# Top-k rounds ahead of the early expert dots, more dots inside the attention steps, and other buffers for half-row gathers

## The diff under test

- VectorE: of the 32 rounds of `best`, 2 become 6 and 2 become 4 inside the early tokens' chain; one is left between the two early routings, and the mask of chosen keys follows. 12 early dots stand ahead of the attention (24 before), 20 inside its steps, 2 or 3 each (1 each before), ahead of `keep_turned`.
- The keys of the stick-breaking heads are stored tile by tile. The half-row gathers use 21 buffers in a new order, three more than before: one in the room of the causal mask, two in the room of those keys, and 10 gathers for `early_y` (8 before) are placed in the attention steps.
- The keys of the routing are loaded in step 5 of 8; the first half of the output weights is loaded in four parts, two of them during attention.
- Output side: `early_y` runs over tiles 8 to 24 behind the output product (8 to 16 before), the rest behind `spread(1)`; the load of q3 and the product `last_queries` stand later; ScalarE's copies follow the new order.
- TensorE: three and four pieces of projection are put ahead of `early_out(0)` and `early_out(1)`, 9 instead of 14 ahead of `early_query(1)`.

```diff
@@ -71,15 +71,20 @@
 DVE_STEPS = ("masked0", "masked1", "logits", "m", "prob", "probT", "part2", "part0", "part3", "product", "merged", "y_scaled", "x1", "h2",
-             "eid0", "eid1", "chosen", "oT_zeroed", "weights", "end_scaled", "end_x1")
-DOTS_AHEAD = 24
-EARLY_Y_AT = (8, 16, 24, 32)
+             "eid0", "chosen", "eid1", "oT_zeroed", "weights", "end_scaled", "end_x1")
+DOTS_AHEAD = 12
+DOTS_AT = (2, 2, 3, 3, 3, 3, 2, 2)
+EARLY_Y_AT = (8, 24, 32)
 GROUPS = OWN // EARLY - 1
...
 FIRST_BUFS = 6
-LAST_FIRST_BUFS = (0, 1, 2, 3, 5, 0, 1, 2)
-SECOND_BUFS = (6, 7, 8, 9, 3, 0, 1, 2, 10, 11, 12, 13, 14, 15, 16, 17)
+LAST_FIRST_BUFS = (5, 0, 1)
+SECOND_BUFS = (6, 7, 8, 9, 18, 2, 19, 20, 3, 0, 1, 10, 11, 12, 13, 14, 15, 16, 17, 4, 6, 7, 8, 9, 2, 3, 0, 1, 10, 11, 12, 13)
+EARLY_IN_STEP = ((17, 18, 32, 33), (34, 35, 36, 37), (19, 20, 21, 38), (22, 23, 24, 39), (25, 26, 27, 40), (28, 29, 30),
+                 (31, 41))
+EARLY_SIGNALS = tuple(f"row_in{b}" for b in range(16)) + ("row_in5", "ada_in0", "ada_in1", "ada_half_in0", "ada_half_in1")
+ROW_SIGNALS = (6, 7, 8, 9, 10, 0, 1, 2, 3, 4, 5)
 EARLY_END = (56, 60, 64, 68)
@@ -183,13 +188,13 @@
     kv = lambda a, n: kv_room[:, a:a + n]
-    k_sbT = kv(0, 4 * D).rearrange("p (j t) -> p j t", j=4)
+    k_sbT = kv(0, 4 * D).rearrange("p (t j c) -> p j t c", t=NT, j=4)
     v_sb = kv(4 * D, 4 * D).rearrange("p (t f) -> p t f", t=NT)
...
 
-    krot = kv(0, NT * 6 * HD).rearrange("p (t g d f) -> p t g d f", t=NT, g=3, d=2)
+    krot = kv(D, NT * 6 * HD).rearrange("p (t g d f) -> p t g d f", t=NT, g=3, d=2)
     SQ_BUFS = 6
@@ -212,7 +217,7 @@
     early_rows = [ring[1][:, u * D:(u + 1) * D] for u in range(4)] + [hr(KC * T, D), x_own] + [
-        ring[2][:, u * D:(u + 1) * D] for u in range(4)] + [hr(u * D, D) for u in range(8)]
+        ring[2][:, u * D:(u + 1) * D] for u in range(4)] + [hr(u * D, D) for u in range(8)] + [causal[:, 0:D], kv(3 * D, D), kv(2 * D, D)]
     last_chunk = kv(8 * D, CHUNK)
...
@@ -308,28 +313,25 @@
 
-        if t < DOTS_AHEAD:
+        if t < 16:
             return t % FIRST_BUFS
-        return LAST_FIRST_BUFS[t - DOTS_AHEAD] if t < ETILES else SECOND_BUFS[(t - ETILES) % len(SECOND_BUFS)]
-
-    last_use = lambda t: max(i for i in range(t) if early_buffer(i) == early_buffer(t))
-
-    def early_signal(t):
-
-        b = early_buffer(t)
-        return b if b < 16 else b - 12
-
-    early_row_sem = lambda t: sem(f"row_in{early_signal(t)}")
+        return LAST_FIRST_BUFS[(t - 16) % 3] if t < ETILES else SECOND_BUFS[t - ETILES]
+
+    last_use = lambda t: max([i for i in range(t) if early_buffer(i) == early_buffer(t)], default=None)
+    early_signal = lambda t: EARLY_SIGNALS[early_buffer(t)]
 
...
 
-        eng.wait_ge(early_row_sem(t), 16 * (sum(early_signal(i) == early_signal(t) for i in range(t)) + 1))
-
-    early_uses = [sum(early_signal(t) == b for t in range(2 * ETILES)) for b in range(ROWBUFS)]
+        name = early_signal(t)
+        before = {"ada_in": DVE_PIECES // 2, "ada_half_in": ADA_PIECES - DVE_PIECES, "row_in": 0}[name.rstrip("0123456789")]
+        eng.wait_ge(sem(name), 16 * (before + sum(early_signal(i) == name for i in range(t)) + 1))
+
+    row_signal = lambda j: f"row_in{ROW_SIGNALS[j % ROWBUFS]}"
 
...
 
-        eng.wait_ge(sem(f"row_in{j % ROWBUFS}"), 16 * (early_uses[j % ROWBUFS] + j // ROWBUFS + 1))
+        before = sum(early_signal(t) == row_signal(j) for t in range(2 * ETILES))
+        eng.wait_ge(sem(row_signal(j)), 16 * (before + j // ROWBUFS + 1))
 
@@ -424,18 +426,28 @@
             load("up1", I["w_up"][1])
+            def out_part(k):
+
+                sp.dma_start(last_chunk[:, k * D:(k + 1) * D], I["w_out"][0][:, k * D:(k + 1) * D]).then_inc(sem("slot_in4"), 16)
+
+            for hb in range(2):
+                sp.wait_ge(sem(f"sb_done{hb}"), 3)
+            out_part(0)
+            for hb in range(2):
+                sp.wait_ge(sem(f"sb_done{hb}"), 7)
+            out_part(1)
             sp.wait_ge(sem("early_dot_done"), ETILES)
+            out_part(3)
             sp.dma_start(x_own, I["x_own"]).then_inc(sem("x_own_in"), 16)
             sp.wait_ge(sem("sa_done"), NT // 2)
-            load("out0", I["w_out"][0])
+            out_part(2)
             sp.wait_ge(sem("up_half_done"), 2)
...
             load("q0", I["w_query"][0])
-            sp.wait_ge(sem("out_first_done"), 1)
-            load("q3", I["w_query"][3])
             sp.wait_ge(sem("y_half_done"), 2)
             load("q1", I["w_query"][1])
+            load("q3", I["w_query"][3])
             sp.wait_ge(sem("qp_done"), 3)
...
@@ -790,7 +802,7 @@
                         e = slice(hb * HD, (hb + 1) * HD)
-                        last = pe.matmul(ps[:, hb, j * w_q:(j + 1) * w_q], k_sbT[e, j, s * P:(s + 1) * P],
+                        last = pe.matmul(ps[:, hb, j * w_q:(j + 1) * w_q], k_sbT[e, j, s, :],
                                          q_T["sb"][e, j * P + q0:(j + 1) * P], start=(j == 0), stop=False,
@@ -853,7 +865,9 @@
             pe.wait_ge(*early_act("mergedT"))
+            fill(3)
             early_out(0)
+            fill(4)
             early_out(1)
@@ -874,7 +888,7 @@
             early_route_scores(0)
-            fill(14)
+            fill(9)
             early_query(1)
...
@@ -1076,12 +1090,11 @@
             spread(2)
-            last_queries()
             spread(3)
...
                 scores(c)
-            early_y(EARLY_Y_AT[2], EARLY_Y_AT[3])
-            pe.wait_ge(sem("h2T_ready"), 3 + GROUPS)
+            last_queries()
+            pe.wait_ge(sem("h2T_ready"), 2 + GROUPS)
 
...
@@ -1239,10 +1252,10 @@
             keep_gate(1, 1)
-            scale_half(9)
             for g, src in ((0, 3), (1, 2)):
...
                 act.copy(q_saT[g], bank(src)).then_inc(sem("qT_ready"), 1)
+            scale_half(9)
 
...
@@ -1436,14 +1449,13 @@
             keep_h2(2)
-            act.wait_ge(sem("h2T_done"), 5)
-            act.copy(last_qT, bank(5)).then_inc(sem("h2T_ready"), 1)
             keep_h2(3)
+            pick_exp(EROUND)
+            keep_shares(0)
             for c in range(1, SCORES_FIRST):
                 keep_scores(c)
-                if c == 1:
-                    pick_exp(EROUND)
-                    keep_shares(0)
+            act.wait_ge(sem("h2T_done"), 3 + GROUPS)
+            act.copy(last_qT, bank(5)).then_inc(sem("h2T_ready"), 1)
             for j in range(NTILES):
@@ -1693,7 +1705,7 @@
             dve.tensor_tensor(e_merged, e_product[:, 0:QUART], e_product[:, QUART:HALF], ALU.add).then_inc(sem("early_dve"), 1)
-            best(2)
+            best(6)
             dve.wait_ge(*early_act("y_squared"))
@@ -1704,7 +1716,7 @@
             dve.scalar_tensor_tensor(e_h2, e_h2, e_norm[1][:, 1:2], e_parts(1), ALU.mult, ALU.add).then_inc(sem("early_dve"), 1)
-            best(2)
+            best(4)
 
@@ -1802,16 +1814,12 @@
             early_route(0)
-            best(3)
-            early_route(1)
-            early_dots(0, 8)
-            best(2)
-            early_dots(8, 16)
-            best(TOPK // 8 - 30)
+            best(TOPK // 8 - 31)
             order(dve.tensor_scalar(work[:], work[:], TAKEN, NEG, ALU.not_equal, ALU.mult))
             dve.tensor_tensor(work[:], work[:], causal[:], ALU.add).then_inc(sem("early_dve"), 1)
+            early_route(1)
+            early_dots(0, DOTS_AHEAD)
             dve.wait_ge(*early_dve("chosen"))
-            early_dots(16, DOTS_AHEAD)
 
@@ -1853,14 +1861,18 @@
                     scale_prob(0)
+                    mask_scores(1)
+                elif n == 1:
+                    scale_prob(1)
                 if n + 1 < NT:
                     smallest(n + 1)
+                dots_done = DOTS_AHEAD + sum(DOTS_AT[:n])
+                early_dots(dots_done, dots_done + DOTS_AT[n])
                 keep_turned(n)
-                if n + 1 < NT:
+                if 0 < n < NT - 1:
                     if n + 1 < MASKED:
...
                     scale_prob(n + 1)
-                early_dots(DOTS_AHEAD + n, DOTS_AHEAD + n + 1)
             dve.memset(oT_sb.rearrange("p (j q) -> p j q", j=HB)[:, :, 0:EARLY], 0.0).then_inc(sem("early_dve"), 1)
...
@@ -2015,30 +2027,34 @@
 
+                used = last_use(t)
                 if t % PK == 0 and t < ETILES:
...
                     pool.wait_ge(*early_pe("s1"))
-                elif FIRST_BUFS <= t < ETILES:
-                    pool.wait_ge(sem("early_dot_done"), last_use(t) + 1)
                 elif t == ETILES:
                     pool.wait_ge(sem("vsb_done"), NT)
-                elif ETILES + 4 <= t < ETILES + 8:
-                    pool.wait_ge(sem("early_dot_done"), last_use(t) + 1)
-                elif t == ETILES + 8:
+                elif early_buffer(t) == 18:
+                    pool.wait_ge(*early_dve("chosen"))
+                elif early_buffer(t) in (19, 20):
+                    for hb in range(2):
```

(49 more changed lines are left out.)

## The computation

```python
def token_mixer(h, positions, w_in, w_up_sb, w_up_sa, w_out):
    ...
    o_sb = stick_breaking_attention(heads(q_sb, N_HEADS_SB), heads(k_sb, N_HEADS_SB), heads(v_sb, N_HEADS_SB))
    ...
    # k_sel = 256 causal keys per query, chosen by the indexer's scores
    o_sa = dsa_attention(q_sa, k_sa, heads(v_sa, N_KV_SA), q_ix, k_ix, w_ix)
    y_sb = o_sb.reshape(B, T, W_SB) @ w_up_sb
    y_sa = o_sa @ w_up_sa
    merged = jax.nn.sigmoid(gate_sb) * y_sb + jax.nn.sigmoid(gate_sa) * y_sa
    return merged @ w_out

def peer_ffn(h, w_query, sub_keys, expert_in, expert_out):
    ...
    s = jnp.einsum('nhpd,hpkd->nhpk', q, sub_keys)          # 8 heads, 2 x 128 keys
    sv, si = lax.top_k(s, PEER_TOPK)                        # 16 of each half, then 16 of 256 pairs
    ...
        a = jnp.einsum('cd,chkd->chk', xc, expert_in[ec])   # 128 experts per token
        act = gc.astype(xc.dtype) * jax.nn.gelu(a, approximate=False)
        return jnp.einsum('chk,chkd->cd', act, expert_out[ec])
```

## The kernel as it stood

| | before |
|---|---|
| time, median of 3 runs | 825.27 us (824.58 to 827.41) |
| profiled execution, its time / span of the slowest core | 824.34 us / 822.5 us |
| spans of the 8 cores | 804.7 to 822.5 us |
| busy: TensorE / VectorE / ScalarE / GpSimd | 77% / 63% / 27% / 31% |
| DMA over the span | 224.31 MB, mean 273 GB/s |
| expert gathers (software queue) | 153.63 MB, 57.6% of the 16 engines' span |
| one top-k round on VectorE: find 8 / replace 8 | 1.23 / 1.21 us |
| one early dot on VectorE | 1.22 us |

### Its profile

How to read it: one execution, slowest core, us unless ns; L and a number is a source line. 1 busy time by engine, 2 the same in 40 slices (tenths; PEclk the granted TensorE clock), 3 DMA queues, 4 the chain that set the end, 5 groups by cost and what they waited for, 6 DMA issues and landing times.

```text
span 822.5 us, 8034 instructions; the slowest of 8 cores (804.7 to 822.5 us)
## 1 busy us (share of the span) xinstructions
PE 630.1 (77%) x2774; PEld 298.4 (36%) x2774; DVE 516.3 (63%) x1189; ACT 222.1 (27%) x545; POOL 252.2 (31%) x240
## 2 busy tenths in 40 slices
PE   3898998999997999358999388666767647383764
PEld 3844753454443444146654056313122101010111
DVE  5526668889552678946641225848586777867644
ACT  1236525233221111026631113303030312132002
POOL 0100352535100025524353211452524334261510
PEclk9999998888877899759999679797989898887999
DMA  8999696973779598744269998999999999999994
GB/s 262 325 336 324 173 284 184 251 247 86 227 226 308 214 285 283 246 139 134 90 180 337 321 329 316 298 338 329 339 333 339 334 334 339 340 326 333 337 336 145
DMA packets 36218, 224.31 MB, mean 273 GB/s; under 512 B 4625, under 2 KB 5009, under 8 KB 18641
## 3 DMA queue, kind: packets, MB, share of 16 engines
q0 software_dynamic: 27072, 153.63, 57.6%
q1 hardware_dynamic: 9104, 70.16, 26.0%
q10 hardware_dynamic: 2, 0.02, 0.0%
HBM read 223.27 MB, written 0.52 MB: 272 GB/s over the span
## 4 chain that ended last, share of the span: by engine, by line
PE 41%; DMA 31%; DVE 16%; issue 6%; ACT 3%; POOL 2%; SPq 0%; DVEq 0%; POOLq 0%; ACTq 0%
DMA h_room<-in_experts,eid 14%; DMA ring<-in_experts,eid 9%; PE ps L544 7%; PE ps L516 7%; PE ps L1093 5%; PE ps L578 3%; DMA ring<-in_w_ada_cols 3%; PE ps L554 3%; DMA kv_room<-in_experts,eid 2%; DMA ring<-in_w_out 2%; DVE eid L1744 2%; DVE ring L1801 1%; PE ps L894 1%; POOL h_room L2034 1%; PE ps L697 1%
## 5 line engine op out<-in xcount | busy, mean ns | idle before, releaser
L1093 PE MATMUL ps<-h_room 128*32 128x512 f32 x144 | 68.6, 689 | 54.1 <-DVE h_room L1939 54.1
L2034 POOL DMA_INDIRECT ring<-in_experts,eid x39 | 38.1, 978 | 139.0 <-PE ps L544 78.0
L1093 PE MATMUL ps<-kv_room,h_room 128*32 128x512 f32 x108 | 54.3, 644 | 32.3 <-DVE h_room L1939 32.3
L1093 PE MATMUL ps<-ring,h_room 128*32 128x512 f32 x132 | 57.2, 620 | 23.9 <-DVE h_room L1939 23.8
L2079 POOL DMA_INDIRECT h_room<-in_experts,eid x36 | 42.5, 1181 | 101.1 <-PE ps L1093 68.9
L544 PE MATMUL ps<-h_room,ring 128*128 128x512 f32 x128 | 68.5, 689 | 0.0
L1957 DVE CUSTOM_DVE_ANT_0 h_room<-h_room,ada_row 128x1024 f32<-128x1024 f32 x36 | 44.0, 1223 | 33.8 <-DMA h_room<-in_experts,eid 33.7
L1457 ACT ACTIVATE h_room<-h_room 128x1 f32<-128x1 f32 x96 | 18.5, 201 | 170.0 <-DVE h_room L1957 169.9
L554 PE MATMUL ps<-ring,h_room 128*128 128x512 f32 x128 | 60.4, 629 | 0.0
L1990 POOL TENSOR_TENSOR ada_row<-ada_row,pair_room 128x512 f32<-128x512 f32 x32 | 43.4, 1357 | 52.8 <-ACT pair_room L1195 51.5
L516 PE MATMUL ps<-ring,h_room 128*128 128x512 f32 x112 | 58.0, 682 | 1.3 <-ACT h_room L1148 1.3
(11 more groups left out here) (327 smaller groups left out, 1084.1 us busy)
## 6 DMA issues: line engine op xcount, KB each, us to landing
ring<-in_w_gate SPq DMA_DIRECT2D x4, 2048.0 KB, 10.1
ada_room<-in_w_ada_rest POOLq DMA_DIRECT2D x8, 1024.0 KB, 7.5
pair_room<-in_w_ada_rest POOLq DMA_DIRECT2D x16, 512.0 KB, 6.2
ada_room<-in_w_query SPq DMA_DIRECT2D x4, 2048.0 KB, 10.9
ring<-in_w_ada_cols SPq DMA_DIRECT2D x3, 2048.0 KB, 18.5
ring<-in_w_query SPq DMA_DIRECT2D x3, 2048.0 KB, 14.2
h_room<-in_xT SPq DMA_DIRECT2D x16, 256.0 KB, 15.7
ada_room<-in_w_up SPq DMA_DIRECT2D x2, 2048.0 KB, 17.7
```

The costliest lines, as they stand in the source:

```text
L1093: last = pe.matmul(ps[tokens, half, :], diag[j % DIAGS], rows[j % ROWBUFS][:, D + half * HALF:D + (half + 1) * HALF], start=(j < GROUPS), ...
L2034: pool.indirect_dma_start(early_rows[early_buffer(t)], None, half_rows, bass.IndirectOffsetOnAxis(ap=eid[:, NPICK - 2 * ETILES + t:NPICK - ...
```

## A guess before measuring

The prediction took DMA to bound the kernel from about 420 us on. Attention ending earlier (15 us), bytes loaded sooner (10 us) and a full queue (1 us) sum to 26 us, so 799 us, range 786 to 815 us.

## Timing with the edit

New time over old: 0.9687, so faster.

The changed kernel takes 799.65 us (median of 4 runs, 796.6 to 811.98), the kernel before in the same rounds 824.92 us (820.35 to 827.41). The ratio is 0.9687, with a 95% interval of 0.9613 to 0.9762: 25 us faster. The profiled execution took 796.6 us, with spans of 777.7 to 794.8 us on the eight cores.

The account below looks back on a forecast made before the run.

Parts of the forecast that it names:

- The tail is bound by bytes from the attention's end: From about 420 us to the end the DMA binds, expert rows arriving at 335 GB/s with a DMA share of 0.99.
- The attention starts 19 us earlier: Ahead of attention, VectorE sheds rounds and 12 dots until TensorE's projections bind; start near 333 us, 19 us gained.
- the 2 to 4 us that the prediction counted for them: Ahead of attention, TensorE's projections become 2 to 4 us shorter through products put into a weight wait.
- About 15 us of rounds leave the path: Ahead of attention, four and two more top-k rounds fill VectorE's waits, taking about 15 us off the path.
- Twenty dots in the loop instead of eight cost about 4 us net: In attention, added dots fit VectorE's waits; 6 us charged for possible row waits, 2 us given back for TensorE's idling.
- The prediction's strongest rival: In GpSimd's queue, gathers delay running-sum additions; every attention step waits for rows, 3 us or more; 832 us, slower 0.05.
- 3.5 MB earlier and a fuller queue: In the tail, 3.5 MB loaded by attention's end save 10.4 us at 335 GB/s; a full queue saves 1 us.
- The term that the queue stays full: In the tail, the shorter row path after the output product should keep the DMA queue full: 1 us.

## Review

### Why the prediction came out where it did

It forecast 799 us and the kernel takes 799.65. That this is so close is luck: the rounds were priced too high in the kernel as it was, the dots moved into the loop too low, and the largest gain was not seen at all; these errors cancel.

- **The tail is bound by bytes from the attention's end.** Held from 560 us on: 335 GB/s at a DMA share of 0.99 before and after. The Trainium skill, "DMA: Bandwidth & Descriptors", Specifications, gives about 358 GB/s as a core's limit from HBM, half of what its stack delivers to two cores; the 335 GB/s seen here lie 6% under it. In a short stretch one core moved more, 399 GB/s from 200 to 210 us on the third core of the kernel before, while the fourth moved 131.
- **The attention starts 19 us earlier, once VectorE's top-k rounds and half its early dots are out of the way, until TensorE's projections bind.** Right in kind: VectorE now waits 8.7 us there for TensorE, where it was late before. By the traces the first logits come 18 us sooner after the early tokens' y, and 7.5 us more were gained ahead of that, a term the prediction lacked. Part of it is ScalarE's order: with the copy of turned queries put back behind the scaling that waits for a load, TensorE waited 4.6 to 11.9 us for it on all eight cores, and the early y came 3 us later by the mean. TensorE's waits for the output weights, into which pieces of projection were put, fell from between 2.5 and 7.2 us on each core to 1.2 us at most, so the 2 to 4 us that the prediction counted for them are borne out in kind.
- **About 15 us of rounds leave the path.** Too large. Put alone into the kernel before, the early rounds brought 6.1 us (ratio 0.9926): the six rounds took 15.5 us with them, but VectorE's waits for the second routing's scores and for rows, which they had partly filled, grew by 7.0 us. With only the rounds put back in the changed kernel the first logits came 4.9 us later, since VectorE's wait of 8.1 us for TensorE took up the rest. That kernel's time was 808.69 us, 9 us more; in its trace the difference stands ahead of the early tokens' y, at a lower granted clock, so it stays open how much of it the rounds cost.
- **Twenty dots in the loop instead of eight cost about 4 us net.** The loop did grow by 3.3 us (70.6 to 73.9 us), and this is the step that failed all the same: it is the difference of two terms, neither sized right. With 24 dots ahead again the loop took 58.2 us. So the 12 more dots and their gathers cost 15.7 us, of which 9.75 us are waits for rows (the prediction charged 6 us for everything), a little more than their absence gains ahead of the loop (13.1 us). Against it stands a gain of 8 to 12 us that the prediction did not see, though it named the move. The prediction's strongest rival, 3 us or more of waiting for rows in each of eight steps, came only in part: 9.75 us in all.
- **The main cause of the measured gain** is that move: the dot of each attention step now stands in VectorE's wait for the turned (transposed) probabilities and no longer between the scaling and the next step's sums. Alone in the kernel before, with the first steps' mask and scaling that go with it, it took the loop from 70.6 to 59.2 us and the kernel from 828.72 to 815.01 us, ratio 0.9825 (0.9796 to 0.9854), 14 of some 26 us. With the old order put back in the changed kernel with 24 dots ahead the loop took 66.2 us instead of 58.2, 8.0 us more. Four steps in which only the dot moved lost 8.2 of the 11.4 us; the share of the first steps' mask and scaling was not run apart. The prediction used the 2.5 us wait as room for the added dots only; it did not ask what the eight old dots, 1.22 us each, cost where they stood.
- **3.5 MB earlier and a fuller queue give 11 us in the tail.** The tail shrank by 10.7 us, and in the trace with the loads put back it was 12.5 us longer. But the same loads make the dots wait inside the loop (9.75 us against 3.4 without them), so by the traces their place is worth 6.3 us in all. The times leave that open: with the loads put back the kernel took 809.32 to 811.42 us in three executions and 794.57 us in the fourth, less than the changed kernel ever did. The Trainium skill, "DMA: Bandwidth & Descriptors", Queues, rings and completion order, says that a DMA engine takes turns between the queues that have work for it, packet by packet; the shorter waits agree with it, though the run moved gathers of the same queue as well and does not separate the two. The term that the queue stays full failed: from 460 to 470 us the DMA share is 0.16.

Alone in the kernel before, the loop body brought 14 us and the rounds 6, by times; the loads' place has 6.3 us and ScalarE's order some 3 us by one trace each. Beside the 25 us measured that leaves no gap to explain, but it is no proof either, since two of the four stand on traces alone. Moving 12 dots behind the start shows no gain of its own. By the traces it costs: from early y to the end the kernel with 24 dots ahead is 5.0 us shorter (537.2 against 542.2), and the die that ended sooner took 773.8 to 784.7 us on its median core, against 783.8 to 790.6. Its time, set by the other die's cores (802.37 us beside 821.31 before, a ratio of 0.977), doesn't show it faster than the changed kernel (0.9687), so that stays open. Open too is why the tail is shorter in the kernels with the shorter loop (394.4 against 401.6 us with the new body alone), with the same bytes to move; the loop is not all of it, as with the rounds early alone the loop stayed at 69.5 us and the tail was 397.0 us.

### What to carry to other kernels

Side work in a loop shared by several engines costs by its place: ahead of the engine's wait it is free up to the length of that wait, and right behind the wait it delays everybody; look for it between the operation that another engine waits for and the wait, before counting how much of it there is. When work is moved from ahead of a loop into it, price the loop's new waits for data as well: here 12 dots of 1.15 us cost 15.7 us. A mean DMA share over the loop does not price them, as they fall where the DMA is full. A hole in a bound tail that waits for a chain of decisions isn't filled by moving bytes; it moves with the chain.

### What the runs showed of the hardware that was not expected

In the kernel before, two cores of one die were granted 0.81 of full clock from 130 us to about 290 us while the two other cores of that die had 1.00 from 130 to 165 and from 200 to 210 us, though from 130 to 165 us TensorE was busy for 33 to 34 us of the 35 on all eight cores. In the changed kernel's profiled execution no core showed this. Where it came in the ten traces it came by pairs of cores, not by dies: from 130 to 165 us the clock was 0.81 or 0.82 on the seventh and eighth core before and with the weighted sum split, on the third to the sixth (half of each die) with the early loads back, on the last four with 24 dots ahead, on six cores with the rounds back and with the rounds early alone, and on all eight with the new loop body alone; every other core had 1.00. The 16 products of 512 columns took 8.57 us on the one kind of core and 7.03 us on the other.

The waits of dots for rows are waits for bytes, which a wide window hides: from 350 to 370 us the changed kernel's slowest core has a DMA share of 0.61 (217 GB/s), and a dot waits 4.41 us there, up to 354.44 us. Cut finer, the DMA is full until the dot runs and idle only behind it:

```profile
346.00:354.40 8.40, 6.19 (x66) 4.64 (x62) 2.89 (x7) 4.68 (x11) 5.32 (x6) 1.00 0.97 296
355.00:360.00 5.00, 0.00 (x0) 0.00 (x0) 4.75 (x11) 1.09 (x3) 3.51 (x3) 0.90 0.32 99
```

The dot that freed its buffer had ended at 342.5 us; the gather was issued at 345.81 us, behind two running-sum additions and another gather in GpSimd's queue, and the next dot on that buffer ran at 354.44 us. So 3.3 us went into GpSimd's order and 8.6 us from issue to use. Half a megabyte takes 1.6 us at 335 GB/s, but in those 8.4 us the DMA moved 2.5 MB, so four other such pieces went with it. On all eight cores the share within the longest such wait, 2.9 to 5.3 us, was 0.97 to 1.00.
